# A mixture of experts in blocks of 32 rows on four 32-column tiles, in place of 64 rows on two

### What does this kernel compute?

```python
D_MODEL, N_GROUPS, EXPERTS_PER_GROUP, TOP_K, D_EXPERT = 1024, 4, 8, 2, 512

def hier_moe(h, lp):
    ...
    g_sel = jnp.argmax(g_logits, axis=-1)
    ...
    top_v, top_i = lax.top_k(e_logits[rows_t, g_sel], TOP_K)
    gate = (jax.nn.softmax(top_v, axis=-1) * g_prob).reshape(-1)
    expert = (g_sel[:, None] * EXPERTS_PER_GROUP + top_i).reshape(-1)
    ...
    def expert_block(a):
        xblk, e = a
        return (jax.nn.silu(xblk @ lp['w_gate'][e]) * (xblk @ lp['w_up'][e])) @ lp['w_down'][e]
    ...
    return jax.ops.segment_sum(yb[dest] * w_s[:, None].astype(yb.dtype), tok_s, num_segments=n_tok)

# in finish_layer
    f = hier_moe(h.reshape(-1, h.shape[-1]), lp).reshape(h.shape)
    return layer_norm(ALPHA * h + f, lp['ln2_g'], lp['ln2_b'])
```

### What was edited?

A block has BT = 32 rows. Its rows are gathered as 128 quarter rows of 256 elements; gate and up run in four 32-column tiles that each make a quarter of the outputs (128 of the gate, 128 of the up), and down in four tiles of 256 outputs. GpSimd keeps four buffers for gathered rows and four for rows to put, asks six blocks ahead, and copies the gathered rows into one staging buffer (`xs`) that TensorE turns. The place tables hold 16-bit integers, and their filling is shared by VectorE and ScalarE in 16 pieces each in place of 4. Places that no token fills go to spare rows of the expert's own. The weights of the sum over two experts are worked out after the blocks, in place of before. Several semaphores are shared between stages.

```diff
-NCOL = NE * NTL
+NCOL = (NE + 1) * NTL
+WCOL = NCOL + NCOL % 2
...
-BT = 64
+BT = 32
 PARTS = P // BT
 EBLK = NTL * PARTS
 NBLK = NE + 2 * LIVE // BT
 DP = D // PARTS
 XCH = KD // PARTS
 HCH = 4 // PARTS
 WSLOTS = 3
+XR = 4
+DVE_SHARE, ACT_SHARE = (0, 1), (2, 3)
+LEAD, AHEAD_X = 6, 3
...
+QF = DE // PARTS
...
-        tokens = r.take("tokens", [P, NE, EBLK], I32)
-        dest = r.take("dest", [P, NE, EBLK], I32)
+        tokens = r.take("tokens", [P, NE + 1, EBLK], I16)
+        dest = r.take("dest", [P, NE + 1, EBLK], I16)
...
+        def spread(put, table, of, add, scale, share):
+
+            for c in share:
+                for o in range(PARTS):
+                    last = put(table[BT * o:BT * o + BT].rearrange("p e (n c) -> p c (e n)", c=PARTS)[:, c, :],
+                               of[BT * c:BT * c + BT, :], scale, float(o + add))
+            return last
...
             def turn_x(b):
 
-                pe.wait_ge(s("x_got"), 16 * b + 16)
+                pe.wait_ge(s("x_here"), b - 1)
                 for k in range(XCH):
-                    last = pe.transpose(ps[:, XB, P * k:P * k + P], xg[:, P * k:P * k + P], ident)
+                    last = pe.transpose(ps[:, XB, P * k:P * k + P], xs[:, P * k:P * k + P], ident)
                 last.then_inc(s("x_tr"), 1)
...
                     for c in range(PARTS):
-                        last = pe.matmul(ps[rows_at(c), GU, :], xb[:, k % XCH, rows_at(k // XCH)],
-                                         we[slot][c][:, 2 * HH * k:2 * HH * k + 2 * HH], start=k == 0,
+                        w = we[slot][c // 2][:, 2 * HH * k:2 * HH * k + 2 * HH].rearrange("p (m f) -> p m f", m=2)
+                        last = pe.matmul(ps[rows_at(c), GU, 0:2 * QF], xb[:, k % XCH, rows_at(k // XCH)],
+                                         w[:, :, QF * (c % 2):QF * (c % 2) + QF], start=k == 0,
                                          stop=k == KD - 1, skip_group_check=True)
...
             def drain_y(done):
 
                 act.wait_ge(s("y_mm"), done)
-                act.wait_ge(s("give_step"), 2 * done - 1)
-                act.activation(yb[:], ps[:, YBK, 0:DP], ACT.Copy).then_inc(s("y_read"), 1)
+                act.wait_ge(s("y_sending"), done)
+                act.activation(yb[:, bass.ds(((done - 1) & (XR - 1)) * DP, DP)], ps[:, YBK, 0:DP], ACT.Copy
+                               ).then_inc(s("y_read"), 1)
...
+            def ready(n, name):
+
+                pool.tensor_tensor(tick[:, n:n + 1], zero[0:1, :], zero[0:1, :], ALU.add).then_inc(s(name), 1)
+
+            def column_of(b):
+                return pool.value_load(blk_i[0:1, bass.ds(b, 1)], min_val=0, max_val=(NE + 1) * EBLK - 1)
+
+            def list_rows(q, m):
+
+                b, n = q * XR + m, m % XR
+                column = column_of(b)
+                pool.tensor_copy(idx[:, n:n + 1], tokens[:].rearrange("p e n -> p (e n)")[:, bass.ds(column, 1)]
+                                 ).then_inc(s("idx_set"), 1)
+
+            def gather(m):
+
+                n = m % XR
+                pool.indirect_dma_start(out=xg[:, DP * n:DP * n + DP], out_offset=None,
+                                        in_=h_rows.rearrange("r (o c) -> (r o) c", o=PARTS),
+                                        in_offset=bass.IndirectOffsetOnAxis(ap=idx[:, n:n + 1], axis=0)
+                                        ).then_inc(s(f"x_got{n}"), 16)
+
+            def take_rows(q, m):
+
+                pool.wait_ge(s(f"x_got{m % XR}"), q * 16 + 16 * (m // XR + 1))
+                pool.wait_ge(s("x_tr"), q * XR + m)
+
+            def ask(b):
+
+                pool.wait_ge(s("idx_set"), b + 1)
+                pool.wait_ge(s("x_asked"), b + 1)
+
+            def stage(m):
+                n = m % XR
+                pool.tensor_copy(xs[:], xg[:, DP * n:DP * n + DP]).then_inc(s("x_here"), 1)
+
+            def ask_and_stage(q, m, first=False):
+
+                b = q * XR + m
+                list_rows(q, m)
+                ask(b)
+                take_rows(q, m - AHEAD_X)
                 if not first:
...
+                    pool.wait_ge(s("x_here"), b - XR - 1)
+                ready(0, "x_asked")
+                stage(m - AHEAD_X)
+                gather(m)
+
+            def give(q, m, first=False):
+
+                b, n = q * XR + m, m % XR
+                column = column_of(b)
+                pool.tensor_copy(idx[:, XR + n:XR + n + 1], dest[:].rearrange("p e n -> p (e n)")[:, bass.ds(column, 1)]
                                  ).then_inc(s("idx_out"), 1)
...
+                pool.wait_ge(s("idx_out"), b + 1)
+                pool.wait_ge(s("y_read"), b + 2)
+                if m >= 2 or not first:
+                    pool.wait_ge(s(f"y_sent{(m - 2) % XR}"), q * 16 + 16 * ((m - 2) // XR + 1))
+                pool.wait_ge(s("y_sending"), b + 2)
+                ready(1, "y_sending")
                 pool.indirect_dma_start(out=y_rows.rearrange("r (o c) -> (r o) c", o=PARTS),
...
+            for m in range(XR):
+                ask_and_stage(0, m + LEAD)
+                give(0, m, True)
+            quads = pool.value_load(last_blk[0:1, NE:NE + 1], min_val=NE // XR - 1, max_val=NBLK // XR - 1)
+            with pool.Fori(1, quads) as q:
+                for m in range(XR):
+                    ask_and_stage(q, m + LEAD)
+                    give(q, m)
+            for m in range(2 * XR - 1):
+                if m < 2:
+                    ask_and_stage(quads, m + LEAD)
...
+                give(quads, m)
+            for n in range(XR):
+                pool.wait_ge(s(f"y_sent{n}"), quads * 16 + 16 * (2 if n < XR - 1 else 1))
+            ready(3, "y_gone")
```

More of the change, by code:

```diff
@@ L20 @@
 I32 = mybir.dt.int32
+I16 = mybir.dt.int16
 U32 = mybir.dt.uint32
@@ L199 @@
 WSLOTS = 3
+XR = 4
+DVE_SHARE, ACT_SHARE = (0, 1), (2, 3)
+LEAD, AHEAD_X = 6, 3
+W_GATE = 8 * NCH
+W_MIX = W_GATE + 16 * KD
+XN_AT = 8 * KD
+WR_AT = 16 * 12
+LN2_AT = 16 * 2
+NCOLS = NBLK + 8
+QF = DE // PARTS
 GU, XB, HB, YBK = 0, 2, 4, 5
@@ L232, in take @@
             def take(self, name, shape, dt=F32):
-                n = 4
+                n = 2 if dt == I16 else 4
                 for k in shape[1:]:
@@ L353, in build @@
         wr_b = r.take("wr_b", [P, KD, NR])
-        at_col = [r.take(f"at_col{n}", [P, NCOL], F32R) for n in range(RING)]
-        count = r.take("count", [P, NCOL])
+        at_col = [r.take(f"at_col{n}", [P, WCOL], F32R) for n in range(RING)]
+        count = r.take("count", [P, WCOL])
         assert r.at <= work
@@ L363, in build @@
         bn = r.take("bn", [P, 2, 6])
-        mv = [r.take(f"mv{n}", [P, 6]) for n in range(2)]
         gcol = r.take("gcol", [P, KD])
@@ L370, in build @@
         falling = r.take("falling", [P, EPG])
-        gtop, elow, etop, gsum, eden, gap, second = (r.take(n, [P, NTL, 1]) for n in
-                                                     ("gtop", "elow", "etop", "gsum", "eden", "gap", "second"))
-        gd, gm, gsel, gexp = (r.take(n, [P, NTL, NG]) for n in ("gd", "gm", "gsel", "gexp"))
+        gtop, elow, etop = (r.take(n, [P, NTL, 1]) for n in ("gtop", "elow", "etop"))
+        gd, gm, gsel = (r.take(n, [P, NTL, NG]) for n in ("gd", "gm", "gsel"))
         ed, em, ed2 = (r.take(n, [P, TB, EPG]) for n in ("ed", "em", "ed2"))
@@ L386, in build @@
         colx = r.take("colx", [P, NTL, 2])
+        rank = r.take("rank", [P, NTL, 2])
+        ring = Region(wr_at)
+        xg = ring.take("xg", [P, XR * DP])
+        yb = ring.take("yb", [P, XR * DP])
+        r = Region(max(r.at, ring.at))
+        mv = [r.take(f"mv{n}", [P, 6]) for n in range(2)]
+        gsum, eden, gap, second = (r.take(n, [P, NTL, 1]) for n in ("gsum", "eden", "gap", "second"))
+        gexp = r.take("gexp", [P, NTL, NG])
+        prow = r.take("prow", [P, NTL, 2])
         cnt_i = r.take("cnt_i", [P, NE], I32)
@@ L391, in build @@
         blk = r.take("blk", [P, 4])
[L392 to L395, removed]
+        blk_i = r.take("blk_i", [1, NCOLS], I32)
+        last_blk = r.take("last_blk", [1, NE + 1], I32)
+        spare = r.take("spare", [P, NE + 2])
         first_i = r.take("first_i", [P, 2], I32)
-        scratch_end = r.at
+        idx = r.take("idx", [P, 2 * XR], I32)
+        tick = r.take("tick", [1, 4])
         third = 4 * GC
@@ L406, in build @@
         r = Region(base + 4 * third)
-        xg = r.take("xg", [P, DP])
-        hid = r.take("hid", [P, DE // PARTS])
+        xs = r.take("xs", [P, DP])
+        sg = r.take("sg", [P, QF])
+        hb = r.take("hb", [P, HCH, P])
         assert r.at <= moe_small - NTL * D * 4
         r = Region(tokens_at)
-        tokens = r.take("tokens", [P, NE, EBLK], I32)
-        dest = r.take("dest", [P, NE, EBLK], I32)
+        tokens = r.take("tokens", [P, NE + 1, EBLK], I16)
+        dest = r.take("dest", [P, NE + 1, EBLK], I16)
         xb = r.take("xb", [P, XCH, P])
+        hid = r.take("hid", [P, QF])
         assert r.at <= work
[L415 to L418, removed]
```

(175 more changed lines are left out.)

56 lines of the change are left out of this document (24 added, 32 removed).

### Where does the old version spend its time?

The page is one execution under the profiler, slowest core; times in us unless marked ns, Lnnn a source line. Parts: engine busy times, 40 slices in busy tenths (PEclk is TensorE's granted clock), DMA queues, the critical chain, the costliest instruction groups (busy, mean ns, idle before and its releaser), DMA issues.

```text
span 1567.6 us, 24594 instructions
## 1 busy us (share of the span) xinstructions
PE 1493.1 (95%) x9050; PEld 995.8 (64%) x9051; DVE 625.5 (40%) x1337; ACT 375.8 (24%) x739; POOL 236.3 (15%) x510
## 2 busy tenths in 40 slices
PE   7989999999999999999997799999988999999887
PEld 7979999889899899998885233333322333333333
DVE  3556666565555555654378411111100111111117
ACT  3133444444444444211221000010100000000004
POOL 0000000000000000001343122222221222222211
PEclk9999999999999999999998799999999999999999
DMA  6311100331111112552227898566999968789976
GB/s 222 88 49 30 40 28 28 112 109 51 42 56 56 55 56 74 186 198 97 61 74 262 333 389 310 207 241 260 382 426 427 427 232 334 292 330 422 426 299 282
DMA packets 62427, 313.31 MB, mean 200 GB/s; under 512 B 8464, under 2 KB 15248, under 8 KB 35696
## 3 DMA queue, kind: packets, MB, share of 16 engines
q1 hardware_dynamic: 52592, 280.68, 46.7%
q0 software_dynamic: 8800, 28.84, 4.8%
q10 hardware_dynamic: 960, 2.75, 0.8%
HBM read 273.54 MB, written 35.95 MB: 197 GB/s over the span
## 4 chain that ended last, share of the span: by engine, by line
PE 82%; DMA 8%; DVE 5%; issue 2%; SPq 1%; ACT 1%; POOL 0%; DVEq 0%; ACTq 0%
PE ps L1113 21%; PE ps L1124 11%; DMA we<-w_moe 5%; PE ps L630 4%; PE ps L899 4%; PE ps L631 4%; PE ps L632 4%; PE ps L900 4%; PE ps L901 4%; PE ps L828 2%; PE ps L792 2%; PE ps L1088 2%; PE ps L810 2%; PE ps L951 2%; PE ps L952 2%
## 5 line engine op out<-in xcount | busy, mean ns | idle before, releaser
L1113 PE MATMUL ps<-we,xb 128*64 128x512 f32 x1728 | 397.8, 601 | 24.0 <-DMA we<-w_moe 21.9
L1113 PEld LDWEIGHTS ps<-we,xb 128*64 128x64 f32 x1728 | 119.5, 138 | 255.1 <-issue 225.3
L1124 PE MATMUL ps<-we,hb 128*64 128x512 f32 x864 | 194.6, 592 | 0.5 <-DVE hb L2054 0.5
L2054 DVE COPY hb<-ps 128x256 f32<-128x256 f32 x54 | 22.9, 425 | 421.2 <-PE ps L1094 421.2
L630 PE MATMUL ps<-xT_hi,win_hi 128*128 128x358 f32 (+1 forms) x432 | 145.2, 336 | 8.3 <-DVE win_lo L1553 8.3
L631 PE MATMUL ps<-xT_lo,win_hi 128*128 128x358 f32 (+1 forms) x432 | 142.4, 330 | 0.0
L632 PE MATMUL ps<-xT_hi,win_lo 128*128 128x358 f32 (+1 forms) x432 | 142.1, 329 | 0.0
L1124 PEld LDWEIGHTS ps<-we,hb 128*64 128x64 f32 x864 | 61.9, 137 | 123.5 <-issue 122.8
L899 PE MATMUL ps<-xT_hi,wgate_hi 128*128 128x352 f32 x384 | 133.7, 348 | 5.1 <-DVE wgate_lo L1718 3.1
L1480 ACT ACTIVATE sg<-ps 128x256 f32<-128x256 f32 x54 | 20.7, 383 | 437.0 <-PE ps L1113 437.0
L900 PE MATMUL ps<-xT_lo,wgate_hi 128*128 128x352 f32 x384 | 124.5, 324 | 0.0
(11 more groups left out here) (363 smaller groups left out, 2366.4 us busy)
## 6 DMA issues: line engine op xcount, KB each, us to landing
we<-w_moe SPq DMA_DIRECT2D x192, 1024.0 KB, 13.5
win_raw<-w_u SPq DMA_DIRECT2D x18, 512.0 KB, 3.7
gates<-sgt SPq DMA_DIRECT2D x48, 176.0 KB, 1.8
back<-gates SPq DMA_DIRECT2D x8, 1056.0 KB, 6.1
wgate_raw<-w_mix SPq DMA_DIRECT2D x16, 512.0 KB, 3.7
yg<-y_rows SPq DMA_DIRECT2D x8, 1024.0 KB, 8.3
xT_raw<-xT SPq DMA_DIRECT2D x8, 536.0 KB, 8.4
kvb<-U SPq DMA_DIRECT2D x1, 4224.0 KB, 16.3
```

What stands on the lines that cost most here:

```text
L1113: last = pe.matmul(ps[rows_at(c), GU, :], xb[:, k % XCH, rows_at(k // XCH)], we[slot][c][:, 2 * HH * k:2 * HH * k + 2 * HH], start=k == 0, ...
L1124: last = pe.matmul(ps[rows_at(c), YBK, 0:DP], hb[:, k % HCH, rows_at(k // HCH)], we[slot][2][:, D * k + DP * c:D * k + DP * c + DP], start ...
```

### How long did it take before?

| | |
|---|---|
| measured | 1569.92 us (1569.58 to 1572.97) |
| the profiled execution's own time | 1569.47 us |
| its span | 1567.6 us |
| TensorE (PE) busy | 1493.1 us, 95% |
| VectorE / ScalarE / GpSimd busy | 625.5 / 375.8 / 236.3 us |
| gate and up products (L1113) | 1728 matmuls, busy 397.8 us, idle before them 24.0 us, 21.9 of it on the weights' DMA |
| down products (L1124) | 864 matmuls, busy 194.6 us, idle before them 0.5 us |
| blocks (SiLU activations, L1480) | 54 |
| first and last down matmul | at 895.2 and 1516.0 us |
| chain that ended last | PE 82%, DMA 8%, DVE 5% |

### What did the forecast say?

TensorE was taken to bound the expert stage most of the time, weight transfers part of it; 108 us saved, less 36 us of weight waits and 5 us of setup and tail, gave some 65 us off: 1508 us, 1465 to 1555.

### Did it help?

Faster: a run takes 4.3% less time than it did.

The changed kernel takes 1502.46 us (1501.95 to 1502.97, four runs) against 1570.35 us before: a ratio of 0.9565, 95% interval 0.9548 to 0.9581, or 67.9 us less. Its span is 1501.0 us, 66.6 us less than before. In the trace the first gate product starts at 876.1 us (876.7 before), the last down matmul ends at 1453.3 us (1516.5 before), and 47.7 us follow (51.1 before). So 62.6 of the 66.6 us lie between the first and the last expert product.

The account below looks back on a forecast made before the run.

Parts of the forecast that it names:

- The four tiles overlap: Expert products: four tiles of 256 outputs overlap as two did, a step 0.214 us, a block 5.9 us.
- The feared outcome: Expert products: instruction issue limits a step to about 0.36 us, kernel near 1760 us; slower was given 0.10.
- The number of blocks: Expert stage: 2112 assignments fill 66 blocks; with part-filled and nearly empty ones, an estimated 85.
- saving of work: Expert stage: TensorE's work falls from about 608 us to 500 us, about 108 us less.
- The loss to the weights: Expert stage: TensorE's waits on weights grow from 24 us to about 60 us, 36 us of the saving lost.
- setup and tail: Before and after the expert stage: more table pieces and the rounding of the tail add perhaps 5 us.
- The rounding that it feared: Tail of the kernel: rounding adds time, counted with the setup's table pieces as perhaps 5 us.

### Why was the prediction right?

**The main cause.** The kernel became 68 us faster because TensorE multiplies fewer padded rows: 83 blocks of 32 rows are 2656 rows, 54 blocks of 64 were 3456, for 2112 real assignments. The time for a row hardly changed (a block takes 5.80 us for 32 rows, 0.181 us each, and took 11.26 us for 64, 0.176 us each), so the saving is in the padding and not in a faster product. When each expert's blocks were rounded up to an even number, so that 3456 rows were multiplied again with all else as changed, the kernel took 1597.9 us, slower than the 1570.6 us of the old one beside it. With a quarter of the weights loaded in both kernels, so that no wait for weights is left, the changed one took 1426.5 us and the old one 1542.2 us: the saving is worth 115.7 us where the weights do not bind.

**The four tiles overlap.** The forecast took a step of four 256-output matmuls at 0.214 us, half of the old step. Measured: 0.216 us. The Trainium skill, page TensorEngine Tiling (Array Packing), section Performance Considerations, gives 4x column tiling for a stationary operand of 32 columns, and the trace agrees: four matmuls of 379 ns each start every 0.216 us. The feared outcome, a step of 0.36 us because instructions are issued too slowly, did not come; no row of the kernel before gave that price, and no run shows such a limit.

**The number of blocks.** The forecast had 85 at 5.9 us, 500 us of work; it was 83 at 5.80 us, 481 us. So the saving of work was put at 108 us, and is 127 us by the block counts (608 to 481) and 116 us by the two runs with a quarter of the weights. The estimate was too low by 8 to 19 us. The two figures differ because the changed kernel has more time beside its blocks: with a quarter of the weights 19 us of its expert stage are not block time, 4 us in the old one. Of the 19 us, 9.7 us are 17 gaps before gate products that no engine or transfer explains.

**The loss to the weights.** The forecast let the idle time at the weights grow by 36 us, from 24 to 60 us. The idle time before the gate products went from 24.0 to 62.7 us, so that term was well sized. But the weights cost more than the idle time: a quarter of the weights took 75.9 us off the changed kernel and 28.4 us off the old one, so 47.5 us of the saving were lost there. The cost that the sum lacked is the clock. Between 1060 and 1460 us, in the windows of 40 us in which TensorE stood idle 9 us or more, the granted clock was at a mean of 0.76 to 0.91, and behind a wait of 4 us it was at 0.50, the lower of its two levels (1.2 GHz in place of 2.4). In such a stretch 24 matmuls took 2.35 us in place of 1.50 us. In all the products ran 50.9 us at the lower level, 3.6 us with a quarter of the weights, and their busy time was 24.5 us longer; in the old kernel these numbers are 8.7, 3.4 and 4.2 us. So of the loss some 28 us are idle time and some 20 us the clock.

**The sum, and luck in it.** The forecast added up 108 us of saving, 36 us of loss to the weights and 5 us for setup and tail: some 67 us off. Measured are 115.7 us of saving, with setup and tail in it, and 47.5 us of loss: 68 us. (That these two give the gain is arithmetic, since both come from the same four times; what shows the loss are the idle time and the clock in the traces.) Three errors, 8 us of saving and 12 us of loss too few and 5 us charged that did not come, nearly cancelled. The mechanism was as forecast, but that 1508 us came within 6 us of 1502.5 us is in part luck.

**GpSimd.** The forecast put its work at 5.6 us a block, just inside TensorE's 5.9 us, with four buffers each way. That it keeps up was right: TensorE showed no wait for staged rows, with all weights or a quarter of them. It had more room than forecast: from 1004.46 to 1009.86 us, one block where TensorE binds, it was busy 3.2 us and, by the profile, waited 1.6 us for ScalarE's copy of the result and 0.3 us for TensorE. It keeps up with several transfers under way: with one gather and one put at a time the kernel took 1525.5 us, 23 us more, with 26.1 us of waits for staged rows. In that run the copy into the staging buffer waited for the newest gather too, so how much of the 23 us the buffers alone are worth is not shown.

**Setup and tail.** The forecast charged 5 us. The first product started 0.6 us earlier than before, and the part after the last expert product was 3.4 us shorter: this term had the wrong sign. The rounding that it feared exists, but 83 blocks happen to need none (83 puts); with 108 blocks GpSimd made 111 puts, and the end was 10 us longer.

### What carries over to other kernels?

When rows are padded to blocks for each expert, count multiplied rows against real ones (here 3456 and 2656 for 2112) before looking at the speed of the product: smaller tiles pay if their step shrinks with them, which two rows of a timeline show. Then put the other floor beside the new one: here the weights' transfers took 40% of the saving back, because experts with one block cannot hide 15 us of transfer behind 5.8 us of work while three slots are the whole lead. Charge such waits with the clock too: 50 us of idle time came with 24 us of slower products. Work made shorter also shortens the period that each transfer must fit into, so one buffer that was enough before may not be afterwards.

### What did the runs show of the hardware that was not expected?

- Waiting for weights costs more than the wait: in the changed kernel 49.8 us of idle time came with 24.5 us of longer products, at a granted clock of 0.76 in the worst 40 us. In the kernel before 22.0 us of idle time came with 4.2 us. Its waits for weights were 12, the longest 2.7 us; the changed kernel has 19, the longest 6.1 us.
- An indirect DMA of 128 rows holds GpSimd for the same time with 1 KB rows (means of 1004 and 1015 ns) as with 2 KB rows (1005 and 1011 ns), so halving the row did not make its issue cheaper.
- With a quarter of the weights the changed kernel shows 17 gaps of up to 1.05 us before gate products with no releaser, and the kernel before shows none. Six of them stand one block apart between 1064 and 1099 us. What makes them was not tried.
